# Eight modulation tiles moved behind the attention loop, their slab load and two rotations shifted in a two-block transformer kernel

**Profile.** How to read it: one execution, slowest core, us unless ns; L and a number is a source line. 1 busy time by engine, 2 the same in 40 slices (tenths; PEclk the granted TensorE clock), 3 DMA queues, 4 the chain that set the end, 5 groups by cost and what they waited for, 6 DMA issues and landing times.

```text
span 1410.7 us, 17571 instructions
## 1 busy us (share of the span) xinstructions
PE 1362.4 (97%) x7007; PEld 1121.8 (80%) x7007; DVE 759.1 (54%) x1233; ACT 639.5 (45%) x1180; POOL 709.3 (50%) x380
## 2 busy tenths in 40 slices
PE   7899899999999999998999999999999999999998
PEld 6676479888888888887777777778888888888886
DVE  5577856776677574547766854424276421312224
ACT  4556635444431441634777754555554322413321
POOL 1248942655564464553333554348707654655560
PEclk8799999999999999999999999999999999999999
DMA  8424551555655553411112111124301232222321
GB/s 325 151 68 132 168 207 60 179 184 205 207 180 191 195 192 131 142 60 60 61 60 82 68 61 60 60 90 150 119 1 60 93 116 90 90 90 92 117 90 59
DMA packets 32049, 167.54 MB, mean 119 GB/s; under 512 B 3552, under 2 KB 4192, under 8 KB 18912
## 3 DMA queue, kind: packets, MB, share of 16 engines
q1 hardware_dynamic: 31968, 166.42, 34.2%
HBM read 164.31 MB, written 2.10 MB: 118 GB/s over the span
## 4 chain that ended last, share of the span: by engine, by line
PE 87%; DVE 5%; ACT 3%; POOL 3%; issue 1%; DMA 1%; SPq 0%; DVEq 0%; ACTq 0%
PE B L552 83%; PE B L971 1%; POOL WL L2293 1%; PE B L796 1%; ACT WH L1192 1%; DVE SC L1955 1%; DMA RAW<-in_x 1%; POOL G L2331 0%; POOL HL L2305 0%; PE B L700 0%; DVE SC L1950 0%; DVE ZF L1863 0%; DVE SC L1786 0%; DVE SC L1770 0%; DVE XT L2001 0%
## 5 line engine op out<-in xcount | busy, mean ns | idle before, releaser
L2293 POOL TENSOR_TENSOR WL<-RAW,WH 128x512 fp32r<-128x512 f32 (+1 forms) x197 | 464.9, 2374 | 479.6 <-ACT WH L1192 434.3
L552 PE MATMUL B<-HH,WH 128*128 128x512 f32 (+2 forms) x1040 | 405.4, 392 | 4.8 <-POOL HL L2305 2.5
L552 PE MATMUL B<-HH,WL 128*128 128x512 f32 (+2 forms) x1040 | 398.0, 385 | 0.0
L552 PE MATMUL B<-HL,WH 128*128 128x512 f32 (+2 forms) x1040 | 386.6, 384 | 0.0
L1192 ACT ACTIVATE WH<-RAW 128x512 fp32r<-128x512 f32 (+1 forms) x197 | 191.7, 1004 | 193.8 <-PE B L552 178.3
L552 PEld LDWEIGHTS B<-HH,WH 128*128 128x128 f32 x1040 | 197.4, 190 | 46.0 <-issue 5.6
L552 PEld LDWEIGHTS B<-HH,WL 128*128 128x128 f32 x1040 | 197.0, 189 | 39.3
L552 PEld LDWEIGHTS B<-HL,WH 128*128 128x128 f32 x1040 | 192.3, 189 | 34.5
L552 PE MATMUL B<-ZR,WH 128*128 128x512 f32 (+1 forms) x624 | 164.6, 352 | 0.7 <-POOL WL L2293 0.7
L2305 POOL TENSOR_TENSOR ZR<-SC,ZR 128x512 fp32r<-128x512 f32 (+1 forms) x72 | 96.9, 1349 | 115.8 <-ACT ZR L1686 50.8
L1872 DVE CUSTOM_DVE_ANT_0 ZF<-ZF,VT 128x1024 f32<-128x1024 f32 x80 | 140.0, 1776 | 17.8 <-DMA ZF<-in_w_ada_rows 17.7
(11 more groups left out here) (246 smaller groups left out, 1788.9 us busy)
## 6 DMA issues: line engine op xcount, KB each, us to landing
RAW<-in_slabs SPq DMA_DIRECT2D x102, 1024.0 KB, 4.9
ZF<-in_w_ada_rows SPq DMA_DIRECT2D x80, 512.0 KB, 4.2
G<-in_w_ada SPq DMA_DIRECT2D x8, 512.0 KB, 10.3
RAW<-in_slabs SPq DMA_DIRECT2D x4, 768.0 KB, 4.3
RAW<-in_x SPq DMA_DIRECT2D x4, 512.0 KB, 7.2
SC<-in_w_ada SPq DMA_DIRECT2D x4, 512.0 KB, 9.9
ZF<-in_w_ada SPq DMA_DIRECT2D x4, 512.0 KB, 10.1
out<-SC SPq DMA_DIRECT2D x8, 256.0 KB, 2.1
```

The costliest lines, as they stand in the source:

```text
L552: return e.matmul(out, l, r, start=start, stop=stop)
L2293: e.tensor_tensor(lo[:, at], k.RAW[:, i % 2, at], hi[:, at].bitcast(F32), ALU.subtract).then_inc(*w.hit((i, q)))
```

**Starting point.**

| what | value |
|---|---|
| median of 3 runs | 1410.9 us (1410.31 to 1412.89) |
| the profiled execution: own time, span | 1412.89 us, 1410.7 us |
| busy, share of the span | TensorE 97%, VectorE 54%, ScalarE 45%, GpSimd 50% |
| the chain that ended last, by engine | PE 87%, DVE 5%, ACT 3%, POOL 3% |
| mean granted TensorE clock | 0.984 |

**Computes.**

```python
mod = silu(c) @ w_ada + b_ada                       # 1024 -> 6 x 1024
sh1, sc1, g1, sh2, sc2, g2 = split(mod, 6)
h = rmsnorm(x, norm1_g) * (1 + sc1) + sh1
proj = h @ w_in                                     # q: 8 heads of 64, k and v: 2, u_pool: 512 columns
q, k = rope(rmsnorm(q, q_norm_g)), rope(rmsnorm(k, k_norm_g))
att = softmax(q @ k.T / 8) @ v
pool = pool_mixer(u_pool, w_pool, pool_scale)       # windowed means minus self, a matmul for each of 4 groups
x = x + g1 * (concat([att, pool]) @ w_out)
h2 = rmsnorm(x, norm2_g) * (1 + sc2) + sh2
x = x + g2 * conv_gated_ffn(h2, ...)
# then second_block(x, c_2, ...), with six modulation vectors of its own
```

**Patch.** Of the 24 tiles of vectors 2, 4 and 3, VectorE did one in each of the steps 9, 11, ... 21 and 22 to 38. Now it does one in each of the steps 9, 11, ... 31 and 32 to 35, and the last eight (vector 3) in a row behind the loop, after `gains` and ahead of the first `residual`. The load of the fourth output slab moves from step 33 to behind the load that follows the fourth of these eight tiles. ScalarE's split of that slab into quarters moves from the output tile m = 0 to m = 1, behind the square and gain of the first tile. The rotation of q1, q2 and q3 (VectorE's add, ScalarE's high half, GpSimd's low half) comes one step earlier.

```diff
-ADA1 = [*range(9, 22, 2), *range(22, 39)]
+ADA1 = [*range(9, 32, 2), *range(32, 36)]
...
 SCALED = {0: "q1", 5: "q2", 9: "q3"}
-HEADS = {s + 3: (x,) for s, x in SCALED.items()}
+HEADS = {s + 2: (x,) for s, x in SCALED.items()}
...
 def ada_plan():
...
-    points = [("1", s) for s in range(STEPS1)]
+    points = [("1", s) for s in range(STEPS1)] + [("2", 0)]
...
-        many = {"1": p in ADA1, "gate": 2, "val": 2, "down": 2 - point[1]}[g]
+        many = {"1": p in ADA1, "2": 8, "gate": 2, "val": 2, "down": 2 - point[1]}[g]
...
     def between1(m, half):
-        if (m, half) in ((0, None), (4, 0), (6, 0)):
-            quarters()
-        if m == 0:
+        if (m, half) in ((0, None), (1, None), (4, 0), (6, 0)):
             quarters()
...
         if s in SCALED:
             head_scaled(SCALED[s])
-        if s - 2 in SCALED:
-            rotated(SCALED[s - 2], *QKS[SCALED[s - 2]][:2])
+        if s - 1 in SCALED:
+            rotated(SCALED[s - 1], *QKS[SCALED[s - 1]][:2])
         ada_point(("1", s))
...
+    ada_point(("2", 0))
+
     def out_tile(m, half):
         residual(("mix", m) if half is None else ("mix", m, half), m, half, 2, ("x1", m, half))
...
     for s in range(STEPS1):
-        if s in (0, 4, 12, 20, 33):
+        if s in (0, 4, 12, 20):
             weights()
         for n in k.chunks["1", s]:
             ada(n + 2)
...
+    for n in k.chunks["2", 0]:
+        ada(n + 2)
+        if n == k.chunks["2", 0][3]:
+            weights()
     for i in range(5, len(k.names)):
```

**Outcome.** The edit cost 1.0% of the run time.

The changed kernel takes 1424.94 us (median of four runs; 1423.48 to 1428.18) against 1410.7, the kernel before's median over four runs: ratio 1.0101, 95% interval 1.0081 to 1.0121, so 14.2 us slower. The profiled execution has a span of 1424.0 us against 1410.7.

What follows compares the result with a forecast made beforehand. TensorE was taken to bound the kernel, so the change matters only where TensorE waits. The sum was 1410.9 + 6.5 (late block, front saving counted) + 2 (slab) = 1419.4; predicted 1419 us, range 1412.5 to 1424, slower 0.85.

Steps and rivals of the forecast that it cites:

- Removed from the loop: Loop steps 22 to 31: half as many modulation tiles shorten GpSimd's chain, 3 us saved; earlier rotation under 1 us.
- The block: Eight tiles ahead of the first residual: start about 189, end near 208 us, 6 to 7 us behind the old first residual.
- The way to a faster kernel that the prediction named: Behind attention: tiles at 1.3 us without transfer waits, block hidden by 199.5, 3 to 4 us saved, 1407; faster 0.10.
- The chain behind it: First residual to the norm's matmul: serial VectorE and ScalarE chain of 16 us, plus some 2 us for the fourth slab.
- The norm's matmul: Behind the residual chain: it slips from 217.42 to about 226 us.

**Why the direction was right and the size too small.**

**The cause.** Eight tiles of modulation work were taken out of VectorE's idle time and put ahead of a serial chain that sets the end. With the tiles' new place alone the kernel took 1422.24 us against 1411.44, ratio 1.0076 (1.0052 to 1.0100), which is 10.7 of the change's 14.2 us. In the trace after the change VectorE sits idle for 10.31 us before the last attention output and then does the block in 20.7 us, so that the first residual starts at 212.29 us instead of 201.48; before, the last eight tiles ran from 172.41 to 196.6 us, while TensorE finished the loop and did the first output tiles. The other parts of the change cost less: the fourth output slab, loaded and split later, about 2.4 us by the times, and the earlier rotation about 1.3 by the traces; with the 10.7 that makes 14.4 us against the 14.2 measured.

**Removed from the loop: the saving was set at 3 us, and none of it arrived.** This is the step that failed. It said that half as many tiles in steps 22 to 31 shorten GpSimd's chain by 3 us, that the earlier rotation gains under 1 us, and that the block of eight therefore starts at 189 us. The timeline of PE before, then after, with the first and the fourteenth of the loop's sixteen groups of score matmuls:

```profile
80.53 0.96 PE L552 MATMUL B<-ZR 64*128 64x512 f32 x6 [0.45 <-ACT V L1329]
153.04 0.97 PE L552 MATMUL B<-ZR 64*128 64x512 f32 x6 [1.03 <-ACT SC L1352]
163.87 0.96 PE L552 MATMUL B<-ZR 64*128 64x512 f32 x6 [2.26 <-ACT SC L1352]
...
80.61 0.96 PE L552 MATMUL B<-ZR 64*128 64x512 f32 x6 [0.47 <-ACT V L1329]
154.38 0.97 PE L552 MATMUL B<-ZR 64*128 64x512 f32 x6 [1.03 <-ACT SC L1352]
```

The thinned tiles, one in every second step, do save, but 1.7 us. From the fourteenth group to the output projection's tenth matmul, the first behind the wait for the last pool group's low half, it is 24.6 us in the three traced kernels with the thinned tiles and 26.3 to 26.4 in the three with the old spacing (here 178.95 - 154.38 and 179.35 - 153.04). The waits that fell (for the pool mean from 3.25 to 1.60 us, for an exp from 2.26 to 1.64) came back for the most part as the next wait in line, 5.15 instead of 2.50, since GpSimd's low halves behind the pool mean still run beside tiles: one took 2.26 us instead of 1.26.

And the earlier rotation costs 1.3 us. From the first to the fourteenth group it is 72.4 us with it and 71.1 without in the traces whose granted clock stays at 1.00 there, 73.8 and 72.5 in those where it falls to about 0.9 for some 10 us. With the rotation alone VectorE waits 1.24 us for GpSimd's sine ahead of a score maximum, and TensorE waits 1.59 us more; that run took 1411.97 against 1411.44 us, ratio 1.0014 (0.9999 to 1.0028), so the traces show the cost and the times do not resolve it.

So in the changed kernel the projection's tenth matmul comes 0.4 us earlier, not 3, and the last attention output not earlier at all, at 190.94 us instead of 190.58. In between, the projection's matmuls start 0.43 us apart, at the lower level of the clock, from that tenth one until 183.8 us, and in the kernel before only from 180.7 until 183.7, elsewhere 0.23 us apart. The block started at 191.62 us and not at 189, the larger half of the miss.

**The block: right in kind, short by 1.7 us.** It was to run from 189 to 208 us, 19 us: two tiles at 1.3 us, then six paced by two buffers at 2.7 us each. It ran from 191.62 to 212.29, 20.7 us: the first two took 3.5 us and the six 2.9 us each. The prediction counted eight tiles in the 20.5 us from 176.09 to 196.6 us of the trace before. There are seven, and the last eight start at 172.41; read so, that stretch gives 2.9 us a tile too, though an attention output and a slab's load stand among them. From the timeline of DVE before, its tiles alone:

```profile
172.41 2.28 DVE L1872 CUSTOM_DVE_ANT_0 ZF<-ZF,VT 128x1024 f32<-128x1024 f32 x1
176.09 2.08 DVE L1872 CUSTOM_DVE_ANT_0 ZF<-ZF,VT 128x1024 f32<-128x1024 f32 x1 [1.31 <-DMA ZF<-in_w_ada_rows]
178.80 1.57 DVE L1872 CUSTOM_DVE_ANT_0 ZF<-ZF,VT 128x1024 f32<-128x1024 f32 x1 [0.62 <-DMA ZF<-in_w_ada_rows]
182.02 1.29 DVE L1872 CUSTOM_DVE_ANT_0 ZF<-ZF,VT 128x1024 f32<-128x1024 f32 x1 [1.64 <-DMA ZF<-in_w_ada_rows]
187.27 1.28 DVE L1872 CUSTOM_DVE_ANT_0 ZF<-ZF,VT 128x1024 f32<-128x1024 f32 x1 [3.96 <-DMA ZF<-in_w_ada_rows]
188.51 1.29 DVE L1872 CUSTOM_DVE_ANT_0 ZF<-ZF,VT 128x1024 f32<-128x1024 f32 x1
192.31 2.08 DVE L1872 CUSTOM_DVE_ANT_0 ZF<-ZF,VT 128x1024 f32<-128x1024 f32 x1 [1.03 <-DMA ZF<-in_w_ada_rows]
194.32 2.31 DVE L1872 CUSTOM_DVE_ANT_0 ZF<-ZF,VT 128x1024 f32<-128x1024 f32 x1
```

That the loads pace it is shown: without six of the loads it took 14.8 us and the kernel 1418.38 us, 8.0 us over the kernel before instead of 14.2. What the estimate treated too lightly is the rest: a tile takes 1.28 us alone and 2.3 us while GpSimd splits a slab, so that even without those loads the block ended 4.5 us behind the old start of the residuals, counted from the projection's tenth matmul (26.6 against 22.1 us). The way to a faster kernel that the prediction named, tiles at 1.3 us, was therefore not open. The Trainium skill, in "SBUF — State Buffer", section "Who interferes with whom", states that a VectorE instruction with two inputs in SBUF contends with a GpSimd instruction that reads SBUF, over a shared pair of ports that one of the two holds at a time; the trace agrees in that both take longer, a tile 2.3 against 1.28 us and a GpSimd low half 2.26 against 1.26.

**The chain behind it: right.** From the first residual to the norm's first matmul it was put at 16 us and 2 us more for the slab's split. It took 18.1 us, and 18.2 with the slab's move alone, against 15.9; that move alone cost about 2.4 us (ratio 1.0017, 1.0001 to 1.0034). The norm's matmul, forecast at 226 us, came at 230.38: 2.6 us from the later start of the block and 1.7 from its length. This brought the time to 1424.94 us, just over the top of the range, 1424, and over the 1419 forecast. About 1 us of the miss shows in no trace: the medians lie 14.2 us apart, the norm's matmuls in the two traces 13.0.

**What the largest wait does not say.** After the change TensorE's largest wait behind attention is 9.62 us for GpSimd's low half of the fourth slab. With the slab and the rotation put back at their old places that wait is gone and the kernel still loses 10.7 us: TensorE waits at the next two places that hang on VectorE, 2.62 and 5.82 us.

**What to carry to other kernels.**

Before work is moved out of a loop to relieve it, look whether the place it goes to is idle time of that engine or the head of its serial chain: a stretch in which an engine waits for another is the free place, and here it was vacated. A block of tiles that is fed by two buffers costs more than its busy time alone: of the 20.7 us here 5.9 went with the loads, and of the other 14.8 a part was the other engine's work beside it, for eight tiles at 1.28 us would be 10.2. And the largest wait in a profile names the last link only; follow the engine named there to what it waited for (here 18.68 us of ScalarE for VectorE) before calling it the cause.

**What the runs showed of the hardware.**

What a lower clock costs depends on where the wait stands. In the changed kernel the matmuls behind the 9.62 us wait start 0.21 us apart until 224.9 us and 0.12 us apart from then on, the lower and the higher of the clock's two levels (the granted clock was 0.75 from 220 to 230 us); it costs nothing there, for TensorE still waits 1.19 us at the norm, and from the norm's first matmul to that of its second half it is 13.8 us as before. With the tiles' new place alone the waits stand right ahead of the norm, and that stretch takes 15.4 us:

```profile
237.19 1.03 PE L552 MATMUL B<-SC,ONES 128*128 128x256 f32 x4
```

237.19 less 221.76 us, against 231.20 less 217.42 in the kernel before: 1.65 us more in that stretch, where the granted clock was 0.69 from 220 to 230 us against 1.00 before. Whether the kernel's end pays for it is not shown: from the norm's first matmul to the end it is 1193.5 us there and 1193.3 before. The Trainium skill, in "TensorE: Matmul & The Clock Gate", section "HAM oscillation — how this bites in real kernels", describes a kernel whose matmul groups each start at the lower clock behind a wait for data; the trace agrees behind the 9.62 us wait, with 0.21 against 0.12 us between matmuls.
